# Another order for the prompt attention's pieces and the last convolution group's products on three engines

### Which function is being tuned?

```python
xh, bg, cg, q, kc, vc, ks, vs, kw, vw, gt = split(rms_norm(x) @ w_in)
# convolution part: 512 channels, 4 groups of 128 in the kernel
u = cg * xh
y = w[0] * u[t-2] + w[1] * u[t-1] + w[2] * u[t]        # short_conv, 3 taps
conv_out = bg * y
# attention part: 8 heads of 64, 2 key/value heads, prompt in 4 tiles of 128 queries
for branch in (compressed, selected, window):
    s = (q @ k.T) * scale + relative_bias
    p = masked_softmax(s)
    o += gate[branch] * (p @ v)
h = x + concat([conv_out, o]) @ w_out                   # then the experts
```

### What does the change do?

The calls on the three engines are put in another order. No call's arguments change but for two: `more(n)` is called 15 times instead of 31, with 48 products in all as before, and `scaled` is called with wider ranges of heads, over the same heads. The body of every function stays as it is.

```diff
# TensorE
             pair(0, 0, 0)
+            pair(0, 1, 0)
             more(4)
-            pair(0, 1, 0)
-            more(2)
             pair(0, 1, 1)
             pair(0, 1, 2)
...
             pair(1, 1, 0)
             pair(1, 1, 1)
+            more(7)
+            pair(1, 1, 2)
+            pair(1, 1, 3)
             probs_T(0, 1, 0)
-            values(0, 0, 0)
-            pair(1, 1, 2)
             more(1)
-            pair(1, 1, 3)
-            more(4)
             pair(1, 2, 0)
             pair(1, 2, 1)
+            more(6)
+            pair(1, 2, 2)
+            pair(1, 2, 3)
             probs_T(0, 2, 0)
-            values(0, 1, 0)
-            pair(1, 2, 2)
-            probs_T(1, 0, 0)
-            values(0, 2, 0)
-            pair(1, 2, 3)
+            more(1)
             pair(2, 0, 0)
-            more(1)
+            values(0, 0, 0)
             pair(2, 1, 0)
             pair(2, 1, 1)
-            probs_T(1, 1, 0)
-            values(1, 0, 0)
-            more(1)
-            probs_T(1, 1, 1)
-            more(1)
-            values(1, 1, 0)
-            more(1)
+            values(0, 1, 0)
+            values(0, 2, 0)
             pair(2, 1, 2)
             pair(2, 1, 3)
-            more(2)
+            probs_T(1, 0, 0)
+            more(7)
             pair(2, 2, 0)
-            more(1)
             pair(2, 2, 1)
-            more(1)
-            probs_T(1, 2, 0)
-            more(1)
-            values(1, 1, 1)
-            more(2)
-            probs_T(1, 2, 1)
-            more(1)
-            values(1, 2, 0)
+            probs_T(1, 1, 0)
             more(1)
             pair(2, 2, 2)
-            more(1)
+            values(1, 0, 0)
+            probs_T(1, 1, 1)
+            pair(2, 2, 3)
+            pair(3, 0, 0)
+            values(1, 1, 0)
+            values(1, 1, 1)
+            probs_T(1, 2, 0)
+            pair(3, 1, 0)
+            pair(3, 1, 1)
+            probs_T(1, 2, 1)
+            more(2)
+            values(1, 2, 0)
+            values(1, 2, 1)
             probs_T(2, 0, 0)
-            more(1)
-            values(1, 2, 1)
-            more(1)
-            pair(2, 2, 3)
-            more(1)
-            pair(3, 0, 0)
-            more(1)
-            pair(3, 1, 0)
-            more(1)
-            pair(3, 1, 1)
-            more(1)
+            more(6)
             probs_T(2, 1, 0)
+            pair(3, 1, 2)
+            pair(3, 1, 3)
...
# VectorE
             block_soft(3)
...
             scaled(2, 1, 0, 2)
-            scaled(2, 1, 2, 4)
-            scaled(2, 1, 4, 6)
-            scaled(2, 1, 6, 8)
-            products(1)
             state()
+            scaled(2, 1, 2, 6)
             tap(0)
-            pair_soft(2, 2, 2)
             tap(1)
+            scaled(2, 1, 6, NH)
+            shares(2, 2)
+            scaled(2, 2, 0, 2)
+            tile_out(1)
+            scaled(2, 2, 2, 4)
+            pair_soft(3, 1, 0)
+            pair_soft(3, 1, 1)
             tap(2)
-            tile_out(1)
...
# ScalarE: the same exponentials and copies in the order that answers to it
+            block_exps(0)
             pair_exps(0, 1, 0)
-            block_exps(0)
-            x_half(0)
             pair_exps(0, 1, 1)
             pair_exps(0, 1, 2)
+            x_half(0)
             pair_exps(0, 1, 3)
...
```

More of the change, by code:

```diff
@@ L1229, in probs_columns @@
                     A(pT[0:r, n % 2, 0, :], ps[0:r, 4, :], C).then_inc(S["b_ca"], 1)
+            block_exps(0)
             pair_exps(0, 1, 0)
-            block_exps(0)
-            x_half(0)
             pair_exps(0, 1, 1)
             pair_exps(0, 1, 2)
+            x_half(0)
             pair_exps(0, 1, 3)
+            probs_columns(0, 0, 0)
             pair_exps(0, 2, 0)
             pair_exps(0, 2, 1)
-            probs_columns(0, 0, 0)
+            block_exps(1)
             pair_exps(0, 2, 2)
             pair_exps(0, 2, 3)
-            block_exps(1)
-            probs_columns(0, 1, 0)
             pair_exps(1, 1, 0)
+            pair_exps(1, 1, 1)
             x_half(1)
-            pair_exps(1, 1, 1)
             pair_exps(1, 1, 2)
             pair_exps(1, 1, 3)
+            probs_columns(0, 1, 0)
             pair_exps(1, 2, 0)
@@ L1252, in _ @@
             pair_exps(1, 2, 2)
-            probs_columns(1, 0, 0)
             pair_exps(1, 2, 3)
-            block_exps(2)
-            probs_columns(1, 1, 0)
             pair_exps(2, 1, 0)
             pair_exps(2, 1, 1)
+            pair_exps(2, 1, 2)
+            probs_columns(1, 0, 0)
+            probs_columns(1, 1, 0)
+            pair_exps(2, 1, 3)
+            block_exps(2)
             probs_columns(1, 1, 1)
-            pair_exps(2, 1, 2)
-            pair_exps(2, 1, 3)
             pair_exps(2, 2, 0)
@@ L1264, in _ @@
             probs_columns(1, 2, 0)
+            pair_exps(2, 2, 2)
             probs_columns(1, 2, 1)
-            pair_exps(2, 2, 2)
+            pair_exps(2, 2, 3)
             probs_columns(2, 0, 0)
-            pair_exps(2, 2, 3)
             block_exps(3)
@@ L1273, in _ @@
             probs_columns(2, 1, 1)
+            pair_exps(3, 1, 2)
             probs_columns(2, 1, 2)
-            pair_exps(3, 1, 2)
             pair_exps(3, 1, 3)
             probs_columns(2, 2, 0)
+            probs_columns(2, 2, 1)
             pair_exps(3, 2, 0)
-            probs_columns(2, 2, 1)
+            probs_columns(2, 2, 2)
             pair_exps(3, 2, 1)
-            probs_columns(2, 2, 2)
             probs_columns(3, 0, 0)
@@ L1284, in _ @@
             probs_columns(3, 1, 0)
-            state_rows()
             pair_exps(3, 2, 3)
@@ L1288, in _ @@
             probs_columns(3, 1, 2)
+            state_rows()
             probs_columns(3, 1, 3)
@@ L1969, in _ @@
             pair(0, 0, 0)
+            pair(0, 1, 0)
             more(4)
-            pair(0, 1, 0)
-            more(2)
             pair(0, 1, 1)
             pair(0, 1, 2)
+            sample_T()
             more(2)
-            sample_T()
             pair(0, 1, 3)
             pair(0, 2, 0)
-            more(4)
+            more(2)
             pair(0, 2, 1)
@@ L1984, in _ @@
             pair(1, 0, 0)
-            more(3)
+            more(1)
             pair(1, 1, 0)
             pair(1, 1, 1)
+            more(7)
+            pair(1, 1, 2)
+            pair(1, 1, 3)
             probs_T(0, 1, 0)
-            values(0, 0, 0)
-            pair(1, 1, 2)
             more(1)
-            pair(1, 1, 3)
-            more(4)
             pair(1, 2, 0)
             pair(1, 2, 1)
+            more(6)
+            pair(1, 2, 2)
+            pair(1, 2, 3)
             probs_T(0, 2, 0)
-            values(0, 1, 0)
@@ L2042, in _ @@
+            pair(3, 1, 1)
+            probs_T(1, 2, 1)
+            more(2)
+            values(1, 2, 0)
+            values(1, 2, 1)
+            probs_T(2, 0, 0)
+            more(6)
             probs_T(2, 1, 0)
+            pair(3, 1, 2)
+            pair(3, 1, 3)
             values(2, 0, 0)
-            more(3)
+            values(2, 1, 0)
             probs_T(2, 1, 1)
-            more(1)
-            values(2, 1, 0)
-            more(1)
+            more(4)
             probs_T(2, 1, 2)
-            more(1)
+            more(4)
@@ L2051, in _ @@
+            probs_T(2, 2, 0)
             values(2, 1, 1)
[L2052 to L2055, removed]
+            values(2, 1, 2)
             pair(3, 2, 0)
-            probs_T(2, 2, 0)
-            values(2, 1, 2)
+            probs_T(2, 2, 1)
             pair(3, 2, 1)
-            probs_T(2, 2, 1)
             values(2, 2, 0)
+            values(2, 2, 1)
+            probs_T(2, 2, 2)
+            pair(3, 2, 2)
             state_T()
-            probs_T(2, 2, 2)
@@ L2064, in _ @@
-            values(2, 2, 1)
-            pair(3, 2, 2)
             probs_T(3, 0, 0)
+            pair(3, 2, 3)
             values(2, 2, 2)
-            pair(3, 2, 3)
             probs_T(3, 1, 0)
@@ L3133, in _ @@
             pair_soft(0, 1, 0)
+            block_probs(0)
             pair_soft(0, 1, 1)
             pair_soft(0, 1, 2)
-            block_probs(0)
-            sample_rows()
             pair_soft(0, 1, 3)
@@ L3140, in _ @@
             pair_soft(0, 2, 1)
-            shares(0, 1)
             pair_soft(0, 2, 2)
-            scaled(0, 1, 0, NH)
             pair_soft(0, 2, 3)
             block_soft(1)
-            shares(0, 2)
+            shares(0, 1)
             pair_soft(1, 1, 0)
-            scaled(0, 2, 0, NH)
+            sample_rows()
             pair_soft(1, 1, 1)
-            block_probs(1)
+            scaled(0, 1, 0, NH)
             pair_soft(1, 1, 2)
             pair_soft(1, 1, 3)
+            shares(0, 2)
@@ L3153, in _ @@
             pair_soft(1, 2, 0)
+            shares(1, 1)
             pair_soft(1, 2, 1)
-            shares(1, 1)
-            scaled(1, 1, 0, 2)
-            scaled(1, 1, 2, 4)
+            scaled(0, 2, 0, NH)
+            scaled(1, 1, 0, 4)
             pair_soft(1, 2, 2)
```

(55 more changed lines are left out.)

### What did one profiled run look like?

One profiled execution on the slowest core, in us unless ns is written; L12 is line 12 of the kernel. 1 busy time (PEld: TensorE's weight loads), 2 busy tenths in 40 slices (PEclk: granted clock), 3 DMA queues, 4 the chain that ended last, 5 costly groups with the idle time before them and its releaser, 6 DMA issues.

```text
span 905.7 us, 11854 instructions
## 1 busy us (share of the span) xinstructions
PE 888.5 (98%) x4539; PEld 464.1 (51%) x4539; DVE 656.8 (73%) x1290; ACT 204.3 (23%) x475; POOL 70.1 (8%) x72
## 2 busy tenths in 40 slices
PE   8999999999999999999999999999999999999998
PEld 7866998776544446444333433334434333333544
DVE  6568986668767764565867768678687686757895
ACT  4122231018645204411111111111111111111411
POOL 4021061000000000110000000000000000000000
PEclk9999999999999999999999999999999999999999
DMA  9752835530008776899999999999999999999502
GB/s 302 221 200 71 248 98 173 185 123 1 1 1 194 287 268 228 314 380 422 416 428 426 425 424 427 425 424 425 427 420 423 420 422 421 420 423 379 215 24 76
DMA packets 70269, 262.83 MB, mean 290 GB/s; under 512 B 11882, under 2 KB 38006, under 8 KB 53412
## 3 DMA queue, kind: packets, MB, share of 16 engines
q1 hardware_dynamic: 64864, 250.73, 70.9%
q0 software_dynamic: 4080, 8.93, 2.9%
q10 hardware_dynamic: 1268, 2.40, 0.7%
HBM read 254.95 MB, written 13.08 MB: 296 GB/s over the span
## 4 chain that ended last, share of the span: by engine, by line
PE 82%; DMA 9%; DVE 4%; SPq 3%; ACT 1%; issue 1%; POOLq 0%; DVEq 0%; ACTq 0%
PE ps L1451 75%; DMA w<-in_w_exp_down 4%; DMA w<-in_w_exp_up 4%; SPq L522 3%; PE ps L1946 2%; PE ps L2233 1%; PE ps L1475 1%; DMA h<-in_x_prompt 1%; PE ps L2274 1%; DMA xg<-hn_rows,sidx 1%; PE ps L1486 0%; PE ps L1949 0%; PE ps L1749 0%; PE ps L1639 0%; DVE probs L3098 0%
## 5 line engine op out<-in xcount | busy, mean ns | idle before, releaser
L1451 PE MATMUL ps<-w,xe 128*64 128x512 f32 x1024 | 228.1, 596 | 3.6 <-DMA w<-in_w_exp_up 3.5
L3516 DVE TENSOR_TENSOR h<-h,ps 128x1024 f32<-128x1024 f32 x120 | 143.2, 1215 | 104.6 <-PE ps L1451 104.5
L1451 PEld LDWEIGHTS ps<-w,xe 128*64 128x64 f32 x1024 | 70.1, 137 | 142.8 <-issue 134.1
L1451 PE MATMUL ps<-w,hT 128*64 128x512 f32 x504 | 115.4, 599 | 2.0 <-DMA w<-in_w_exp_down 2.0
L1451 PE MATMUL ps<-yk,ST 128*128 128x512 f32 (+1 forms) x320 | 105.2, 431 | 0.1
L1392 ACT ACTIVATE sg<-ps 64x256 f32<-64x256 f32 x64 | 24.1, 377 | 245.0 <-PE ps L1451 244.6
L984 POOL DMA_INDIRECT xg<-hn_rows,sidx x32 | 31.9, 998 | 611.7 <-PE ps L2233 375.3
L1451 PEld LDWEIGHTS ps<-yk,ST 128*128 128x128 f32 (+1 forms) x320 | 48.5, 174 | 56.3 <-issue 27.2
L1403 ACT ACTIVATE yk<-ps 64x512 fp32r<-64x512 f32 x64 | 38.0, 593 | 148.2 <-PE ps L1451 147.4
L1451 PEld LDWEIGHTS ps<-w,hT 128*64 128x64 f32 x504 | 33.3, 136 | 69.2 <-issue 69.0
L1451 PE MATMUL ps<-xT,wring 128*128 128x272 f32 x192 | 54.0, 408 | 0.0
(11 more groups left out here) (478 smaller groups left out, 1216.1 us busy)
## 6 DMA issues: line engine op xcount, KB each, us to landing
w<-in_w_exp_down SPq DMA_DIRECT2D x27, 2048.0 KB, 28.2
w<-in_w_exp_gate SPq DMA_DIRECT2D x32, 1024.0 KB, 30.3
w<-in_w_exp_up SPq DMA_DIRECT2D x32, 1024.0 KB, 31.1
w<-in_w_exp_gate SPq DMA_DIRECT2D x14, 2048.0 KB, 17.4
w<-in_w_exp_up SPq DMA_DIRECT2D x14, 2048.0 KB, 22.4
w<-in_w_exp_down SPq DMA_DIRECT2D x9, 1024.0 KB, 12.1
wring<-in_w_in SPq DMA_DIRECT2D x12, 512.0 KB, 6.8
h<-in_x_prompt SPq DMA_DIRECT2D x8, 512.0 KB, 6.0
```

The lines of the kernel that those rows point to most:

```text
L1451: return nc.tensor.matmul(out, l, r, start=start, stop=stop, skip_group_check=skip)
L3516: TTn(h[0:r, t, :], h[0:r, t, :], both(b, r), ALU.add).then_inc(S["hadd"], 1)
```

### How long did it take before?

| what | before |
| --- | --- |
| time, median of 3 runs | 907.23 us (904.5 to 907.38) |
| the profiled execution's own span | 905.7 us |
| TensorE busy in the span | 888.5 us, 98% |
| VectorE busy | 656.8 us, 73% |
| ScalarE busy | 204.3 us, 23% |
| granted TensorE clock | 9 tenths or more in all 40 slices |
| chain that ended last | TensorE 82%, DMA 9%, VectorE 4% |
| DMA | 262.83 MB, mean 290 GB/s |

### Faster or slower?

Faster: a run takes 0.65% less time than it did.

| what | before | after |
| --- | --- | --- |
| time, median of 4 runs each, taken together | 905.87 us | 899.69 us |
| ratio, 95% interval | | 0.9935 [0.9918, 0.9952] |
| span of the profiled execution | 905.7 us | 897.5 us |
| first scores of tile 0 start | 197.11 us | 196.45 us |
| first product of the output projection starts | 299.04 us | 293.11 us |

The text on the change says 15 calls of `more`; the list of the changed kernel has 14, with the same 48 products.

A forecast was written before the change was run, and what follows sets the result against it. The prediction took TensorE to bound the kernel from 198 to 300 us. Removed portions (2.4 to 3.2 us), a few tenths at most elsewhere and half of 0.7 us of waits summed to about -2.7 us: 904.5 us, range 902.2 to 907.3.

The forecast's parts named there:

- What bounds the stage: From 198 to 300 us TensorE bounds the kernel; its named waits there are 0.5 and 0.2 us.
- new short waits: Named waits leave 0.7 us at best; half returns, above all before the last tile's first pairs.
- The price of a turn: A convolution portion inserted between two pairs costs about 0.4 us above its work, a bit less for 512 columns.
- The sum of what goes: In the attention stage, 8 portions at 0.3 to 0.4 us plus half the waits: about -2.7 us.
- count of 8 such portions: The diff takes out about 8 portions standing between two pairs, worth 2.4 to 3.2 us.
- portions between transposes and value products: These look almost free on TensorE; their going brings a few tenths of a us at most.
- The way to the other side: VectorE falls behind; TensorE waits some 2 us at three third/fourth-tile places: 910.5 us; slower by over 0.3%, chance 0.08.
- It arrives at the end: The stage's gain of about 2.7 us reaches the kernel's end, since expert loads are released and start earlier.

The follow-up runs named there:

- six other kernels: Variants of the kernel before (grouping alone; other splits) or the changed kernel (splits, interleaved transposes, value products apart): 905.31, 902.63, 904.17, 902.64, 904.85, 902.92 us.
- three experiments: Changed kernel with value products drawn apart, 902.64 us; with portions split and value products drawn apart, 904.85 us; with portions split only, 902.63 us.

### Why was the prediction wrong?

**The main cause.** TensorE changed the form of its operations 26 times less (64 instead of 90) in the attention stage, and each change costs it about 0.19 us; the weight load of the next piece then starts with its matmul and not ahead of it. (The forms are full, 128\*128, for convolution products and transposes; 64 rows for pairs of score products; 64 columns for value products.) The stage fell from 101.93 to 96.66 us. With the new order on all other engines kept and the changes brought back to 90, by splitting portions of convolution products and drawing value products apart, the stage took 101.64 us and the kernel 904.85 against 904.73 before. The other half: with the portions grouped alone, in the old order, TensorE saved the same 3.25 us on the products and waited 2.5 us longer for VectorE and ScalarE, and the kernel stayed as it was, 905.31 against 905.26. Fewer changes of form earn the time; the new order is what lets them be had without waits.

**What bounds the stage: right.** The prediction said TensorE, with 0.7 us of named waits. It expected half of these to come back as new short waits. The size is near, the way was another: the wait of 0.24 us for ScalarE's copy went, the one of 0.46 us for VectorE in the last tile stayed (0.45), and no new one came. It feared one most where VectorE now puts taps and scalings ahead of the last tile's first pairs (two taps and five calls of `scaled` stand there in the list); none came there.

**The price of a turn: right where it was read. The sum of what goes: too small, and this is the step that failed.** The prediction priced a portion inserted between two pairs at 0.3 to 0.4 us. That is two changes of form, and about 0.2 us for each agrees; for pairs of 512 columns it is no less than for others (two adjacent ones take 1.92 us, one between other forms 1.06). Its count of 8 such portions also holds: 13 portions stood between two pairs before, and 5 do after. At 0.4 us they are 3.2 us and 16 changes of form. For everything else it put a few tenths at most, and there the other ten changes lie. No term had the value products, which stood alone 22 times before and 10 times after, the rest in twos; they took 0.92 us less. Drawing value products apart again, with not one portion touched, cost 1.73 us for 11 changes. No term had the four portions between a value product and a pair either, of which none is left. Products and pairs together lost 4.2 us, where the sum had 2.4 to 3.2. What it said of portions between transposes and value products is right, as they add no border: a block of transposes and one product take 1.42 us up to the value product (238.40 to 239.82 before), against 0.97 for the block directly before value products (261.85 to 262.82 after) and 0.46 for a product in a portion. Counting borders between forms in both lists, 90 and 64, at half of the 0.4 us, would have given 5.2 us.

The sum itself was also a little low by its own terms: 2.4 to 3.2 us and half of 0.7 give 2.8 to 3.6 us, and the forecast took 2.7.

**The way to the other side: it did not come.** The prediction feared waits of 2 us at three places of the third and fourth tile. The changed kernel has one named wait in the stage, 0.45 us, and it is not for scores to be read. The fear was not idle: with the portions grouped alone, in the old order, TensorE waited 3.2 us, 1.8 of them at four places for VectorE to read scores.

**It arrives at the end: right.** The output projection starts 5.93 us earlier, of which 0.66 us were there before the stage began, where the two kernels do the same; with the portions grouped alone, also the same up to there, the stage began another 0.66 us earlier, so this is scatter. The measured gain is 5.9 us (4.3 to 7.4), and the stage gives 5.27 of it. The first load of expert weights behind the stage is issued at 293.98 us instead of 299.92, earlier as it said. The span fell by 8.2 us, more than that. Of the rest, 1.48 us is a wait for the gathered rows of the first expert, which the profile before shows and the one after does not. In the six other kernels that wait was 0, 1.87, 0, 2.69, 0.27 and 1.11 us, in no relation to the stage, so it is no part of the change's effect by anything shown here.

**The distance.** The forecast of 904.5 was 4.8 us off 899.69. 1.4 us of that is the start: it went from a median of 907.23 us of three runs, and the four runs measured beside the changed kernel gave 905.87. 2.6 us is the stage, 5.3 instead of 2.7. The last 0.9 us is within the interval, and what it is was not settled.

The mechanism as a page has it: the Trainium skill, TensorEngine Tiling (Array Packing), section Key Properties, says that changing the tiling mode drains TensorE, while going to another tile of the same mode does not. The trace of the changed kernel fits this: at a change from pairs to transposes the weight load had idled 0.55 us and started together with its matmul (233.20), and from transposes to products it started 0.11 us ahead (234.03). What share of the 0.19 us is drain and what is the load that can't be hidden was not measured.

### What carries over to other kernels?

When TensorE is the bound and its list mixes matmuls of full, row-split and column-split forms, count the borders between forms in the list, not the small pieces; each was worth 0.16 to 0.21 us here, and products and transposes, which have the same form, could be interleaved for nearly nothing. Group by form, but reorder what feeds the pieces along with it: grouping alone gave everything back in waits for VectorE and ScalarE. A high busy share of TensorE hides such costs (99% of this stage before and after), so read differences of starts, the same piece before the same and before another form.

### What did the runs show of the hardware?

- A change of form cost 0.16, 0.19 and 0.23 us on average in three experiments with 11, 26 and 16 of them, with named waits unchanged at 0.46 us; the last is 0.21 without a stall of 0.33 us on a weight load. A product of 0.46 us held its place for 0.55 us with another form on one side, and for 0.66 with another form on both.
- A named wait can cost more than its length. In the kernel with the portions grouped alone the waits rose by 2.5 us, and the pairs, by 0.10 us for each end, took 2.0 us more than elsewhere.
- Between convolution products and transposes, which both use all 128 rows and keep the form, the first weight load starts 0.10 to 0.23 us ahead of its matmul. Where the form changes it starts at most 0.03 us ahead, in the kernel before and in the changed one.
- A block of transposes that follows another at once waits for ScalarE's copy of the first, 1.19 to 1.21 us, three times where the portions between them had been taken away.
